# A fused transformer block on one core: the second half of x's columns is scaled and added by GpSimd at both residuals

## The chip, the cores and the metric

The kernel runs on one core of one Trainium2 chip. The metric is the device time of one execution in microseconds (us), as the median of several runs; lower is better. The core's engines run side by side and meet at semaphores: TensorE (PE in the rows; its weight loads are PEld), VectorE (DVE), ScalarE (ACT), GpSimd (POOL), and SyncE (SP), which here only issues transfers.

## The reference

Two transformer blocks, one after the other, on x of 256 tokens by 2048 columns, all in float32. Cut to what matters here:

```python
# first block
h = rmsnorm(x, pre_mix_g);  proj = h @ w_in            # attention of two kinds follows
mix = concat([o_a, o_b]) @ w_out                       # 2048 x 2048
x = x + rmsnorm(mix, post_mix_g)                       # residual 1
h = rmsnorm(x, pre_ffn_g)
u = causal_dwconv(h @ w_up, conv_w, conv_b)            # 2048 x 11264
y = (gelu(gate) * val) @ w_down                        # 5632 x 2048
x = x + rmsnorm(y, post_ffn_g)                         # residual 2
# second block
h = rmsnorm_2(x, norm_mix);  ... = split(h @ w_in_2)   # the first group of columns is gla_q, gla_k
...                                                    # three mixers, w_out_2, cross attention
return rmsnorm_2(x, final_norm)
```

where `rmsnorm(x, g) = x * rsqrt(mean(x*x) + EPS) * g`, row by row.

## The kernel before, in words

**Tiling.** The 256 tokens are two blocks (`b` = 0, 1) of 128 rows, one row to a partition. `x_tok` holds x so, 128 x 2 x 2048 float32. A projection needs its activations with the columns on the partitions, so `x_tok` is turned by TensorE, 128 x 128 at a time: 16 chunks `c` of 128 columns, each from both blocks. ScalarE copies a turned chunk out of PSUM as `hT_hi` (times the norm's gain), VectorE writes the rest of its precision as `hT_lo`. Weights come in pieces of 2 chunks' rows by 512 columns (512 KB); SyncE loads a piece into one of 4 slots of `raw`, ScalarE rounds it to `w_hi` (L566), VectorE takes the difference `w_lo` (L1117), and TensorE multiplies hi by hi, hi by lo and lo by hi (L1947 to L1949). A group of 8 pieces makes 512 output columns. `split(u)` is the step of ScalarE or VectorE for piece `u`.

**Order.** Nothing is scheduled by a program: every engine has its list of instructions written out in the code, with waits on semaphores. `side(j)` is what an engine does between pieces `j` and `j + 1` of a group.

**The two residuals.** Both have the same form. After the last group of w_out (or w_down), the result times its gain stands in `work` (or `y_tok`), and ScalarE has summed the squares. VectorE makes the factor of each row (`total_squares`, `rstd`: L1176, L1160, L1162, with a root on ScalarE, L624, between) and then adds: `onto_x_rows` (L1445; `onto_rows`, L1553, at the second) does x += factor * work for 1024 columns of one block in one instruction and counts up `x_added`. There are four such instructions at each residual:

```python
onto_x_rows(0, (0, 1))      # first half of the columns, both blocks
f_chunks(range(2))          # hT_lo of chunks 0, 1 (L1454)
onto_x_rows(1, (0,))        # second half, block 0
f_chunks(range(2, 4))
onto_x_rows(1, (1,))        # second half, block 1
f_chunks(range(4, 8))
```

TensorE meanwhile issues 24 small matmuls (`stay_warm`, L2011), waits for `x_added` 1, issues 8 more, waits for `x_added` 2, turns chunks 0 to 7 (L2263; L2302 at the second residual), and starts the next group (w_up, or gla_qk) on chunks 0 and 1 as soon as their `hT_lo` is there. In `f_side(0)`, behind that group's first piece (chunks 0 and 1), it waits for `x_added` 4 and turns chunks 8 to 11; in `f_side(1)`, behind chunks 2 and 3, it turns chunks 12 to 15. The second residual's `x_side` is the same with `x_added` 8. The factor of the following norm is applied late, on the outputs, so only the sum of squares of x has to come later: ScalarE's `f_squares(0)` squares the first half behind its 8 copies, `f_squares(1)` the second half in `f_side(2)`.

**GpSimd** has constants at the start, four multiplies at L513 in the attention, a few transfers, and four at L549 near the end. Behind `mm_done` of w_down it issues, at the second residual, five transfers (L521 to L525) and makes tables (L526 to L540) that VectorE's `level_masks` (L1595 on) and TensorE's `gate_mm` (L2336) read.

Of the kernel before, what the change touches and what calls it, by code (L numbers as in the profile page):

```python
# [20 lines left out]
ALU = mybir.AluOpType  # L21
# [3 lines left out]
P = 128  # L25
# [89 lines left out]
def build(nc, A, out):  # L115
    with ExitStack() as ctx:
# [68 lines left out]
        with ExitStack() as scope:  # L185
# [91 lines left out]
        gain_loaded, y_scaled, x_added = sem("gain_loaded"), sem("y_scaled"), sem("x_added")  # L277
# [17 lines left out]
        mem_loaded, hsq_done, hsum_done, hmean, hroot, hrstd, hscaled, hgated = [  # L295
            sem(n) for n in ("mem_loaded", "hsq_done", "hsum_done", "hmean", "hroot", "hrstd", "hscaled", "hgated")]
# [172 lines left out]
        def _(pool):  # L469
# [46 lines left out]

            pool.wait_ge(mm_done, FIRST_PIECE[GROUP["w_down"][0]])
            pool.dma_start(ffn_gain[:, :], A["post_ffn_g"][0].partition_broadcast(P)).then_inc(gain_loaded, 16)

            pool.wait_ge(mm_done, FIRST_PIECE[GROUP["gla_qk"][0]])  # L520
# [32 lines left out]
        def _(act):  # L553
# [268 lines left out]
            def f_squares(c):  # L822
                for b in range(NB):
                    act.wait_ge(x_added, 1 + 2 * c + b)
                    square(x_tok[:, b, c * D // 2:(c + 1) * D // 2], part_sq[:, b, c:c + 1], squares, junk[:, 0:D // 2])
# [65 lines left out]
            def x_squares_of(c):  # L891
                for b in range(NB):
                    act.wait_ge(x_added, 5 + 2 * c + b)
                    square(x_tok[:, b, c * D // 2:(c + 1) * D // 2], part_sq[:, b, c:c + 1], squares, junk2[:, 0:D // 2])
# [213 lines left out]
        def _(dve):  # L1108
# [365 lines left out]
            onto_x_rows(1, (0,))  # L1474
            f_chunks(range(2, 4))
            onto_x_rows(1, (1,))
# [108 lines left out]
            onto_rows(1, (0,))  # L1585
            x_chunks(range(2, 4))
            onto_rows(1, (1,))
# [356 lines left out]
        def _(pe):  # L1944
# [322 lines left out]
            def f_side(j):  # L2267
                if j == 0:
                    pe.wait_ge(x_added, 4)
                    pe.wait_ge(banks_free, evacuated(GROUP["w_out"][-1]))  # L2270
                    f_chunks(range(8, 12))
                if j == 1:
                    pe.wait_ge(loT_done, 2 * KC + 4)
                    f_chunks(range(12, 16))
# [31 lines left out]
            def x_side(j):  # L2306
                if j == 0:
                    pe.wait_ge(x_added, 8)
                    pe.wait_ge(banks_free, evacuated(GROUP["w_down"][3]))
                    x_chunks(range(8, 12))  # L2310
                if j == 1:
                    pe.wait_ge(loT_done, 3 * KC + 4)
                    x_chunks(range(12, 16))
# [6 lines left out]
            for n in (5, 6):  # L2320
                stay_warm(7, 8)
                pe.wait_ge(x_added, n)
# [231 lines left out]
```

## Time and profile before

| | us |
|---|---|
| median of 3 runs (lowest to highest) | 1639.31 (1638.73 to 1639.33) |
| the profiled execution, its own time | 1638.54 |
| its span, first to last instruction | 1636.7 |
| TensorE busy | 1620.3 (99%), 11092 matmuls |
| VectorE busy | 1016.6 (62%) |
| ScalarE busy | 864.5 (53%) |
| GpSimd busy | 25.5 (2%), 51 instructions |
| granted TensorE clock, mean | 0.998 |
| HBM read | 291.53 MB, 179 GB/s over the span |

The profiled execution's own time is 1.8 us above its span, and 0.77 us under the median. A row of the timeline reads: start, duration, engine, line, operation, output<-input, xcount for neighbours merged into one row, and in brackets how long the engine had been idle before and what ended that. Neighbours on one engine overlap a little in the records (one starts while the other drains), so a merged row is shorter than the sum of its parts. Residual 1 is at 345 us, residual 2 at 1074 us.

### The profile page before, as it was taken

The numbers are of one execution on the slowest core, as the hardware profiler recorded it, in microseconds if no ns is written. First come the engines' busy times: TensorE is split into PE (matmuls) and PEld (weight loads), VectorE is DVE, ScalarE is ACT, GpSimd is POOL, SyncE is SP. The second block draws the span as 40 slices with busy tenths as digits, with TensorE's granted clock in tenths as the row PEclk, the third lists the DMA queues.
The fourth block names the chain that finished last, engine by engine and source line by source line (L and its number), as shares of the span: only waits on it lengthen the run. The fifth ranks groups of instructions, "written<-read, shape, count | busy, mean of one in ns | idle before, by whom it ended". The sixth has DMA issues, their size and how long they took to land.

```text
span 1636.7 us, 28082 instructions
## 1 busy us (share of the span) xinstructions
PE 1620.3 (99%) x11092; PEld 1478.2 (90%) x11092; DVE 1016.6 (62%) x1386; ACT 864.5 (53%) x1218; POOL 25.5 (2%) x51
## 2 busy tenths in 40 slices
PE   9999999999999999999999999999999999999997
PEld 9999988889999999999988888888998888898896
DVE  5556576566666767776664444475665555776556
ACT  6455476455554455555454344364443795655545
POOL 2000010000000000000000000010000000000000
PEclk9999999999999999999999999999999999999999
DMA  8655534645666666656675666665656557555561
GB/s 266 178 163 151 154 117 150 192 148 170 198 197 205 193 193 192 190 183 190 192 234 184 185 214 189 177 186 142 194 168 181 154 158 241 187 173 177 173 192 75
DMA packets 155598, 294.86 MB, mean 180 GB/s; under 512 B 13460, under 2 KB 16200, under 8 KB 154872
## 3 DMA queue, kind: packets, MB, share of 16 engines
q1 hardware_dynamic: 154632, 289.76, 57.9%
q0 software_dynamic: 848, 3.90, 0.7%
q8 instruction: 60, 0.98, 0.2%
q14 instruction: 26, 0.21, 0.0%
q10 hardware_dynamic: 32, 0.01, 0.0%
HBM read 291.53 MB, written 2.10 MB: 179 GB/s over the span
## 4 chain that ended last, share of the span: by engine, by line
PE 96%; DVE 2%; ACT 1%; DMA 0%; issue 0%; POOL 0%; DVEq 0%; SPq 0%; ACTq 0%
PE bank L1947 30%; PE bank L1949 30%; PE bank L1948 30%; PE upper L2109 1%; PE upper L2129 1%; PE upper L2363 1%; PE bank L2149 0%; PE bank L2150 0%; PE bank L2148 0%; DVE w_lo L1117 0%; PE upper L2407 0%; DVE x_tok L1445 0%; DMA raw<-in_w_in 0%; PE upper L2455 0%; PE upper L2490 0%
## 5 line engine op out<-in xcount | busy, mean ns | idle before, releaser
L1117 DVE TENSOR_TENSOR w_lo<-raw,w_hi 128x1024 fp32r<-128x1024 f32 (+2 forms) x548 | 656.9, 1210 | 483.8 <-ACT w_hi L566 479.7
L566 ACT ACTIVATE w_hi<-raw 128x1024 fp32r<-128x1024 f32 (+2 forms) x548 | 566.5, 1047 | 526.1 <-PE bank L1949 512.4
L1947 PE MATMUL bank<-hT_hi,w_hi 128*128 128x256 f32 x2176 | 604.9, 278 | 2.2 <-DVE hT_lo L1454 0.6
L1948 PE MATMUL bank<-hT_lo,w_hi 128*128 128x256 f32 x2176 | 602.0, 277 | 0.0
L1949 PE MATMUL bank<-hT_hi,w_lo 128*128 128x256 f32 x2176 | 602.0, 277 | 0.0
L1947 PEld LDWEIGHTS bank<-hT_hi,w_hi 128*128 128x128 f32 x2176 | 408.7, 188 | 3.9 <-issue 3.1
L1948 PEld LDWEIGHTS bank<-hT_lo,w_hi 128*128 128x128 f32 x2176 | 409.0, 188 | 0.1
L1949 PEld LDWEIGHTS bank<-hT_hi,w_lo 128*128 128x128 f32 x2176 | 408.8, 188 | 0.0
L1947 PE MATMUL bank<-w_hi,hT_hi 128*128 128x512 f32 (+1 forms) x640 | 249.3, 390 | 0.0
L1949 PE MATMUL bank<-w_hi,hT_lo 128*128 128x512 f32 (+1 forms) x640 | 246.2, 385 | 0.0
L1948 PE MATMUL bank<-w_lo,hT_hi 128*128 128x512 f32 (+1 forms) x640 | 245.9, 384 | 0.0
L1949 PEld LDWEIGHTS bank<-w_hi,hT_lo 128*128 128x128 f32 x640 | 120.1, 188 | 24.2
L1947 PEld LDWEIGHTS bank<-w_hi,hT_hi 128*128 128x128 f32 x640 | 120.2, 188 | 23.7 <-issue 0.7
L1948 PEld LDWEIGHTS bank<-w_lo,hT_hi 128*128 128x128 f32 x640 | 120.3, 188 | 22.8
L1949 PE MATMUL bank<-w_hi,g_lo 128*128 128x512 f32 x352 | 137.0, 389 | 0.0
L1948 PE MATMUL bank<-w_lo,g_hi 128*128 128x512 f32 x352 | 137.0, 389 | 0.0
L1947 PE MATMUL bank<-w_hi,g_hi 128*128 128x512 f32 x352 | 136.9, 389 | 0.0
L1949 PEld LDWEIGHTS bank<-w_hi,g_lo 128*128 128x128 f32 x352 | 66.1, 188 | 13.8
L1948 PEld LDWEIGHTS bank<-w_lo,g_hi 128*128 128x128 f32 x352 | 66.1, 188 | 13.7
L1947 PEld LDWEIGHTS bank<-w_hi,g_hi 128*128 128x128 f32 x352 | 66.1, 188 | 13.7
L1490 DVE SCALAR_TENSOR_TENSOR cv_val<-bank,coef,cv_val 128x255 f32<-128x255 f32 (+1 forms) x88 | 36.3, 475 | 22.1 <-ACT cv_val L844 22.1
L1490 DVE SCALAR_TENSOR_TENSOR cv_gate<-bank,coef,cv_gate 128x255 f32<-128x255 f32 (+1 forms) x88 | 36.3, 475 | 22.1 <-ACT cv_gate L844 22.1
(406 smaller groups left out, 1200.6 us busy)
## 6 DMA issues: line engine op xcount, KB each, us to landing
raw<-in_w_in SPq DMA_DIRECT2D x180, 512.0 KB, 4.2
raw<-in_w_up SPq DMA_DIRECT2D x176, 512.0 KB, 4.4
raw<-in_w_down SPq DMA_DIRECT2D x80, 512.0 KB, 4.6
raw<-in_w_out SPq DMA_DIRECT2D x64, 512.0 KB, 4.1
raw<-in_w_xkv SPq DMA_DIRECT2D x16, 512.0 KB, 4.4
raw<-in_w_down SPq DMA_DIRECT2D x16, 256.0 KB, 3.1
raw<-in_w_xq SPq DMA_DIRECT2D x8, 512.0 KB, 3.7
raw<-in_w_xo SPq DMA_DIRECT2D x8, 512.0 KB, 3.7
```

Source lines behind the costliest of these rows:

```text
L566: act.activation(w_hi[:, s, at:at + n], raw[:, s, 0:n], ACT.Copy).then_inc(hi_ready, 1)
L1117: dve.tensor_tensor(w_lo[:, s, at:at + n], raw[:, s, 0:n], w_hi[:, s, at:at + n].bitcast(F32), ALU.subtract).then_inc(lo_ready, 1)
L1490: ins = dve.scalar_tensor_tensor(out=cv[:, ft, back:S], in0=ps[:, 0:S - back], scalar=coef[:, e, tap, ft:ft + 1], in1=cv[:, ft, back:S], o ...
L1947: pe.matmul(o, l_hi, r_hi, start=start, stop=False, skip_group_check=True)
L1948: pe.matmul(o, l_hi, r_lo, start=False, stop=False, skip_group_check=True)
L1949: return pe.matmul(o, l_lo, r_hi, start=False, stop=stop, skip_group_check=True)
L2109: ins = pe.matmul(bank[4 + t][:, lo:hi], q, k, start=b == 0, stop=swa, skip_group_check=True)
L2129: ins = pe.transpose(bank[turned_bank(p) + t][:, c * P:(c + 1) * P], probs[:, p % 2, t, c * P:(c + 1) * P], ident[:, :])
L2363: ins = pe.matmul(bank[4 + 2 * b + h % 2][:, t * P:(t + 1) * P], src[po:po + HD, 1, t, b * P:(b + 1) * P], src[po:po + HD, 0, t, qb * P:(q ...
```

## The change

At both residuals VectorE does only the first half of the columns: the two later instructions of `onto_x_rows(1, ...)` and of `onto_rows(1, ...)` go. GpSimd does the second half, in ranges of 512 columns (`c` = 2, 3): for each range a multiply in place of `work` (or `y_tok`) for each block, then an add into `x_tok` for each block, so 8 instructions at each residual. They start at the same semaphore as VectorE's first half (`rstd_ready`). TensorE waits for `x_late` 2 (first range) before it turns chunks 8 to 11, and for `x_late` 4 before chunks 12 to 15, where it had one wait for `x_added` 4. ScalarE's squares of the second half wait for `x_late` 4. The second residual is alike (`x_late` 6 and 8), and there GpSimd's five transfers and tables come behind its 8 instructions. The numbers of `x_added` that later waits use shift with it.

```diff
@@ GpSimd
+            def late_columns(rows, k, n):
+                pool.wait_ge(rstd_ready, n)
+                for c in (2, 3):
+                    for b in range(NB):
+                        part = rows[b][:, c * W:(c + 1) * W]
+                        pool.tensor_tensor(part, part, st(k)[:, b:b + 1].broadcast_to([P, W]), ALU.mult).then_inc(late_scaled, 1)
+                    for b in range(NB):
+                        late[0] += 1
+                        pool.wait_ge(late_scaled, late[0])
+                        pool.tensor_tensor(x_tok[:, b, c * W:(c + 1) * W], rows[b][:, c * W:(c + 1) * W],
+                                           x_tok[:, b, c * W:(c + 1) * W], ALU.add).then_inc(x_late, 1)
+            late = [0]
+            late_columns([work[:, b, :] for b in range(NB)], 2, 3)
+
             pool.wait_ge(mm_done, FIRST_PIECE[GROUP["w_down"][0]])
             pool.dma_start(ffn_gain[:, :], A["post_ffn_g"][0].partition_broadcast(P)).then_inc(gain_loaded, 16)
 
+            late_columns(y_tok, 4, 5)
             pool.wait_ge(mm_done, FIRST_PIECE[GROUP["gla_qk"][0]])
...
@@ ScalarE: f_squares, and x_squares_of with 8 and 3
-                    act.wait_ge(x_added, 1 + 2 * c + b)
+                    if c:
+                        act.wait_ge(x_late, 4)
+                    else:
+                        act.wait_ge(x_added, 1 + b)
...
@@ VectorE
             onto_x_rows(0, (0, 1))
             f_chunks(range(2))
-            onto_x_rows(1, (0,))
             f_chunks(range(2, 4))
-            onto_x_rows(1, (1,))
             f_chunks(range(4, 8))
...
             onto_rows(0, (0, 1))
             x_chunks(range(2))
-            onto_rows(1, (0,))
             x_chunks(range(2, 4))
-            onto_rows(1, (1,))
             split(FIRST_PIECE[GROUP["gla_qk"][0]] + SLOTS - 2)
             x_chunks(range(4, 8))
...
@@ TensorE: f_side, and x_side with 6 and 8
                 if j == 0:
-                    pe.wait_ge(x_added, 4)
+                    pe.wait_ge(x_late, 2)
                     pe.wait_ge(banks_free, evacuated(GROUP["w_out"][-1]))
                     f_chunks(range(8, 12))
                 if j == 1:
                     pe.wait_ge(loT_done, 2 * KC + 4)
+                    pe.wait_ge(x_late, 4)
                     f_chunks(range(12, 16))
```

The order of instructions on VectorE around residual 1, before (L1445 adds onto x, L1454 makes `hT_lo`, L1514 copies the convolution's coefficients, L1117 is the split of a weight piece):

```order
L1162 RECIPROCAL stat<-stat 128x2
L1445 SCALAR_TENSOR_TENSOR x_tok<-work,stat,x_tok 128x1024 x2
L1454 SCALAR_TENSOR_TENSOR hT_lo<-upper,gains,hT_hi 128x256 x2
L1445 SCALAR_TENSOR_TENSOR x_tok<-work,stat,x_tok 128x1024
L1454 SCALAR_TENSOR_TENSOR hT_lo<-upper,gains,hT_hi 128x256 x2
L1445 SCALAR_TENSOR_TENSOR x_tok<-work,stat,x_tok 128x1024
L1454 SCALAR_TENSOR_TENSOR hT_lo<-upper,gains,hT_hi 128x256 x4
L1514 COPY coef<-conv 128x16 x2
L1117 TENSOR_TENSOR w_lo<-raw,w_hi 128x1024 x2
```

and with the change (the same code lines, numbered 23 higher, and 21 higher for the coefficients):

```order
L1185 RECIPROCAL stat<-stat 128x2
L1468 SCALAR_TENSOR_TENSOR x_tok<-work,stat,x_tok 128x1024 x2
L1477 SCALAR_TENSOR_TENSOR hT_lo<-upper,gains,hT_hi 128x256 x8
L1535 COPY coef<-conv 128x16 x2
L1140 TENSOR_TENSOR w_lo<-raw,w_hi 128x1024 x2
L1477 SCALAR_TENSOR_TENSOR hT_lo<-bank,gains,hT_hi 128x256 x4
```

The two single adds between the chunks are gone; `hT_lo` of chunks 0 to 7 follows without a break. The first two adds stay where they were.

GpSimd's list with the change, from the transfer of residual 1's gain to the first tables of the second block (L523 multiplies, L527 adds):

```order
L515 DMA mix_gain<-in_post_mix_g 128x2048
L523 TENSOR_TENSOR work<-work,stat 128x512 x2
L527 TENSOR_TENSOR x_tok<-work,x_tok 128x512 x2
L523 TENSOR_TENSOR work<-work,stat 128x512 x2
L527 TENSOR_TENSOR x_tok<-work,x_tok 128x512 x2
L534 DMA y_all<-in_post_ffn_g 128x2048
L523 TENSOR_TENSOR y_all<-y_all,stat 128x512 x2
L527 TENSOR_TENSOR x_tok<-y_all,x_tok 128x512 x2
L523 TENSOR_TENSOR y_all<-y_all,stat 128x512 x2
L527 TENSOR_TENSOR x_tok<-y_all,x_tok 128x512 x2
L538 DMA gate_up<-in_w_gla_gate_up 16x256
L539 DMA gate_up<-in_w_gla_gate_up 16x256
```

Before, the transfers of `mix_gain`, `y_all` and `gate_up` stood behind one another with nothing between them.

## Rows read from the trace of the kernel before

**Rows 1.** page, the chain that ended last: share of the span by engine

```profile
PE 96%; DVE 2%; ACT 1%; DMA 0%; issue 0%; POOL 0%; DVEq 0%; SPq 0%; ACTq 0%
```

**Rows 2.** waits of TensorE: line <- whom, us in total, times, longest

```profile
PE upper L2011 <- DVE x_tok L1445: 1.1, 1, 1.1
...
PE bank L1947 <- DVE hT_lo L1454: 0.6, 1, 0.6
```

**Rows 3.** timeline of VectorE, residual 1

```profile
345.25 0.17 DVE L1162 RECIPROCAL stat<-stat 128x2 f32<-128x2 f32 x1 [0.33 <-ACT stat L624]
345.45 2.48 DVE L1445 SCALAR_TENSOR_TENSOR x_tok<-work,stat,x_tok 128x1024 f32<-128x1024 f32 x2
...
350.34 1.28 DVE L1445 SCALAR_TENSOR_TENSOR x_tok<-work,stat,x_tok 128x1024 f32<-128x1024 f32 x1
...
352.32 1.28 DVE L1445 SCALAR_TENSOR_TENSOR x_tok<-work,stat,x_tok 128x1024 f32<-128x1024 f32 x1
```

**Rows 4.** timeline of TensorE and ScalarE, residual 1

```profile
353.15 0.28 PE L1948 MATMUL bank<-hT_lo,w_hi 128*128 128x256 f32 x1
353.26 0.28 PE L1949 MATMUL bank<-hT_hi,w_lo 128*128 128x256 f32 x1
353.65 1.09 PE L2263 MATMUL bank<-ident,x_tok 128*128 128x128 f32 x8
...
357.41 1.04 PE L2263 MATMUL upper<-ident,x_tok 128*128 128x128 f32 x8
...
353.89 1.99 ACT L566 ACTIVATE w_hi<-raw 128x1024 fp32r<-128x1024 f32 x2
```

**Rows 5.** timeline of VectorE and GpSimd, attention, 214 to 221 us

```profile
214.28 0.17 DVE L1362 RECIPROCAL stat<-stat 128x2 f32<-128x2 f32 x1 [1.16 <-ACT stat L753]
214.37 1.20 DVE L1117 TENSOR_TENSOR w_lo<-raw,w_hi 128x1024 fp32r<-128x1024 f32 x1
...
215.49 2.06 DVE L1117 TENSOR_TENSOR w_lo<-raw,w_hi 128x1024 fp32r<-128x1024 f32 x1
...
214.53 1.94 POOL L513 TENSOR_TENSOR work<-work,stat 128x512 f32<-128x512 f32 x1 [191.34 <-DVE stat L1362]
...
214.53 3.92 POOL L513 TENSOR_TENSOR work<-work,stat 128x512 f32<-128x512 f32 x2 [191.34 <-DVE stat L1362]
...
218.41 2.03 POOL L513 TENSOR_TENSOR work<-work,stat 128x512 f32<-128x512 f32 x2
```

**Rows 6.** VectorE by line and form, 150 to 214 us: xcount | busy, mean ns

```profile
L1117 DVE TENSOR_TENSOR w_lo<-raw,w_hi 128x1024 fp32r<-128x1024 f32 x17 | 20.8, 1226 | 24.1 <-ACT w_hi L566 24.1
```

**Rows 7.** timeline of VectorE and TensorE, residual 2

```profile
1074.64 2.48 DVE L1553 SCALAR_TENSOR_TENSOR x_tok<-y_all,stat,x_tok 128x1024 f32<-128x1024 f32 x2
...
1082.71 1.22 DVE L1117 TENSOR_TENSOR w_lo<-raw,w_hi 128x1024 fp32r<-128x1024 f32 x1
...
1082.55 0.28 PE L1949 MATMUL bank<-hT_hi,w_lo 128*128 128x256 f32 x1
1082.85 1.09 PE L2302 MATMUL bank<-ident,x_tok 128*128 128x128 f32 x8
...
1086.61 1.03 PE L2302 MATMUL upper<-ident,x_tok 128*128 128x128 f32 x8
```

**Rows 8.** windows of residual 1: us, busy by engine, then granted clock (PEclk)

```profile
342.90:347.98 5.08, 3.85 (x33) 2.96 (x32) 4.36 (x7) 1.58 (x5) 0.00 (x0) 1.00 0.44 136
347.98:350.57 2.59, 1.97 (x16) 1.76 (x17) 1.02 (x3) 1.90 (x6) 0.00 (x0) 1.00 0.00 0
```

**Rows 9.** timeline of GpSimd, VectorE and TensorE, second block: the tables and their readers

```profile
1072.55 0.52 POOL L521 DMA_DIRECT2D gate_up<-in_w_gla_gate_up  x1 [238.96 <-PE bank L1949]
...
1077.47 0.29 POOL L540 TENSOR_SCALAR_AFFINE_SELECT tri_neg<-tri_neg 128x128 f32<-128x128 f32 x1
...
1104.46 0.29 DVE L1595 TENSOR_TENSOR xor_s<-xor_s,xor_t 128x128 int32<-128x128 int32 x1
...
1119.31 1.13 PE L2336 MATMUL upper<-gate_up,inter 33*128 33x256 f32 x4
```

More of the change, by code:

```diff
@@ L276, in build @@
                              "probs_T", "probsT_copied", "pv_done", "out_done")]
-        gain_loaded, y_scaled, x_added = sem("gain_loaded"), sem("y_scaled"), sem("x_added")
+        gain_loaded, x_added, x_late, late_scaled = sem("gain_loaded"), sem("x_added"), sem("x_late"), sem("late_scaled")
         sq_first, mul_first, sums_ready = sem("sq_first"), sem("mul_first"), sem("sums_ready")
@@ L294, in build @@
             sem(n) for n in ("sgu_sq", "sgu_mean", "sgu_root", "sgu_rstd", "sgu_vn", "sguT_done", "sguT_ready", "sgu_mixed", "sgu_done")]
-        mem_loaded, hsq_done, hsum_done, hmean, hroot, hrstd, hscaled, hgated = [
-            sem(n) for n in ("mem_loaded", "hsq_done", "hsum_done", "hmean", "hroot", "hrstd", "hscaled", "hgated")]
+        mem_loaded, hsq_done, hsum_done, hmean, hroot, hrstd, hscaled = [
+            sem(n) for n in ("mem_loaded", "hsq_done", "hsum_done", "hmean", "hroot", "hrstd", "hscaled")]
         xs_done, xmax_done, xneg_done, xexp_done, xrecip_done, xnorm_done, xpT_done, xpT_copied, xo_done, xo_hi, xo_lo = [
@@ L892, in x_squares_of @@
                 for b in range(NB):
-                    act.wait_ge(x_added, 5 + 2 * c + b)
+                    if c:
+                        act.wait_ge(x_late, 8)
+                    else:
+                        act.wait_ge(x_added, 3 + b)
                     square(x_tok[:, b, c * D // 2:(c + 1) * D // 2], part_sq[:, b, c:c + 1], squares, junk2[:, 0:D // 2])
@@ L2307, in x_side @@
                 if j == 0:
-                    pe.wait_ge(x_added, 8)
+                    pe.wait_ge(x_late, 6)
                     pe.wait_ge(banks_free, evacuated(GROUP["w_down"][3]))
@@ L2312, in x_side @@
                     pe.wait_ge(loT_done, 3 * KC + 4)
+                    pe.wait_ge(x_late, 8)
                     x_chunks(range(12, 16))
@@ L2319, in _ @@
             stay_warm(7, 16)
-            for n in (5, 6):
+            for n in (3, 4):
                 stay_warm(7, 8)
```

## Prediction, made before the changed kernel ran

> **What bounds the kernel now.** The chain that ended last is read first: 96% of it is TensorE's own instructions [rows 1], which is busy 1620.3 of 1636.7 us. So work that leaves VectorE is worth nothing in itself; only where TensorE stands still can a change to VectorE's list move the time. Those places are in the waits of TensorE. Two belong to residual 1: 1.1 us in which it waits for L1445 to add the first block, and 0.6 us for the first `hT_lo` [rows 2]; residual 2 has the same pair. The chain there is: factor (L1162) ready at 345.42, then two adds of 1024 columns until 347.93 [rows 3], then the turning of the first chunks, their copies `hT_hi` and `hT_lo`, and the first product. Each 0.1 us by which the second add ends later is 0.1 us for the kernel.
>
> The third place is shorter than the list of waits shows. Products in this stretch start 0.11 us apart (353.15, 353.26), but from the last of chunk 1 to the turning of chunk 8 it is 0.39 us, and the turning starts at 353.65 [rows 4], as the fourth add ends: 352.32 + 1.28 = 353.60 [rows 3]. So 0.28 us are lost to the wait for `x_added` 4. At residual 2 the same step is 1082.55 to 1082.85, 0.30 us [rows 7], and 0.19 are lost. From there TensorE runs at its pace; chunks 12 to 15 are turned at 357.41 [rows 4] and at 1086.61 [rows 7].
>
> **What goes.** The third and fourth add leave VectorE, 1.2 us each behind one another. The fourth one's wait goes, if the first GpSimd range is in time: -0.28 and -0.19. The rest of the 2.4 us only lets `hT_lo` of chunks 2 to 7 come earlier, which nothing waits for: chunk 2 is wanted behind the turning at 353.65, and its `hT_lo` was made from 351.6 on, behind the third add (350.34 + 1.28), two microseconds ahead. That is costed at nothing; the cover is chunks 0 and 1, 2.7 us of products.
>
> **What it costs the two adds that stay.** This is the term that decides. GpSimd now starts on the same semaphore as VectorE's first add. The trace has one place where GpSimd multiplies beside VectorE's work on two SBUF inputs: at 214 us [rows 5]. There the first split (L1117, 214.37, 1.20 us) is undisturbed, GpSimd's first multiply starts at 214.53 and takes 1.94 us, the second split starts at 215.49 and takes 2.06, the second multiply takes 3.92 - 1.91 = 2.01, and the last two, beside instructions that read PSUM, 2.03 for both. Alone a split of this form takes 1.226 us [rows 6]. The reading: they take turns, whole instructions at a time. The multiply waits for split 1 to end, split 2 waits for multiply 1 (2.06 - 1.23 = 0.83 us), multiply 2 waits for split 2. I take this for the adds of the residual: VectorE's first add starts 0.03 us behind the factor (345.42 to 345.45) [rows 3], GpSimd started 0.08 behind its own (214.45 to 214.53) [rows 5], so VectorE is first, GpSimd second, and VectorE's second add third. It ends 0.83 us later, at 348.76, and with it all of TensorE's work behind: +0.83 at each residual. The bounds: 0, if these adds hold or do not need what the splits need (no row shows an add of this form beside GpSimd), and 1.03 + 0.83 = 1.9, if GpSimd is first. I take the middle one, because the queue of this row (VectorE, GpSimd, VectorE, each ready while the other runs) is the queue of the residual.
>
> The Trainium skill, "SBUF — State Buffer", section "Who interferes with whom", speaks against the change: a VectorE instruction with two SBUF inputs and a GpSimd one that reads SBUF exclude each other, and the second to issue blocks fully. For the splits this trace agrees (2.06 against 1.23). That it holds for any VectorE instruction with two SBUF inputs, these adds among them, no row here shows; by it the term is the 0.83.
>
> **Whether GpSimd is in time.** In the row the second multiply ended 0.9 us behind VectorE's second split (218.45 against 217.55), and the two free ones follow 1.0 us apart [rows 5]. So at residual 1: VectorE's second add ends 348.76, GpSimd's second multiply 349.65, and six more at 1.0 bring the two adds of the first range to 351.7 and those of the second to 355.7. Wanted are they at 353.37 + 0.83 = 354.2 and at 357.41 + 0.83 - 0.28 = 357.96: room of 2.5 and 2.3 us. `hT_lo` reads PSUM and one SBUF input; L513's last two ran at 1.0 beside such work. The next splits (two SBUF inputs) wait for ScalarE's `w_hi` from 353.89 [rows 4] on, plus 0.83 plus 1.0, so they begin as GpSimd ends. Cost 0.
>
> At residual 2 all is the same, counted from 1074.64 + 2.48 + 0.83 = 1077.95 [rows 7]: the first range is in at 1080.85, wanted at 1083.5. But here VectorE has a split between chunks 3 and 4 (1082.71 before, [rows 7]); without 2.4 us of adds and 0.83 later it asks at 1081.1, takes a turn of 1.2 from GpSimd's sixth, and the next split may take one from its eighth. So the second range is in between 86.1 and 87.2 (1080.85 + 4 + one or two turns of 1.2), wanted at 1086.61 + 0.83 - 0.19 = 1087.25. Just in time: 0, and up to 0.5 if an add is a little dearer than a multiply. That VectorE's splits wait up to 1.0 us for a turn is covered: each piece is split two to three pieces (over 5 us) ahead of its products.
>
> For the price of an add no row stands: L513 and L549 multiply by one number per row. Bounds are 1.0 (free) and 2.01 (the longest of rows 5); I take 1.0, as both read two SBUF operands and write one. The Trainium skill, "GPSIMD Engine Reference", section "3.1 Elementwise — side-by-side cycle accounting", gives 4497 ns for an add of 2048 float32 a row, a quarter of which is 1.12. By it, four adds would cost 0.5 us more at each residual, which moves the sum only at residual 2, by some 0.4.
>
> **What GpSimd's queue holds behind it.** At residual 2 five transfers and the tables took 1072.55 to 1077.76; they now begin at some 1087 and end at 1092. Their readers are VectorE at 1104.46 and TensorE's `gate_mm` at 1119.31 [rows 9]: 12 us and more. Cost 0; without that cover they would cost what they are late. Behind residual 1 only a transfer that waits until 833 us. ScalarE's squares of the second half come behind its copies of chunks 8 to 15, so behind the turning at 357.96: not earlier than the last add.
>
> **Sum.** 0.83 x 2 - 0.28 - 0.19 = +1.2 us on the profiled execution's 1638.54, 1639.7. That execution lies 0.77 under the median of the runs, 1639.31; on the median the forecast is **1640.5 us**. About 0.2% (3.3 us) is what a measurement of this kernel can tell from no change, so 1636.0 to 1642.6 is "the same".
>
> **Rivals.**
> *No turn is lost.* The adds do not collide with GpSimd, or VectorE keeps its place for both. Then only -0.47 stays: 1638.8. For it: no row shows this form beside GpSimd. Against: the split in rows 5 did lose its place. Chance 0.2.
> *GpSimd is first.* Its start was 0.08 behind a factor, VectorE's 0.03, a margin of 0.05 us. If it wins, both adds wait, 1.9 in place of 0.83: +2 x 1.9 - 0.47 = +3.3, 1642.6, on the edge of "slower". Chance 0.1.
> *GpSimd's adds are slow, and TensorE waits at chunks 12 to 15.* This one ends slower. Room is 2.3 us at residual 1 and 0.1 to 1.2 (say 0.7) at residual 2; four adds stand ahead of the second range. At 2.01 an add they are 4.0 later: 1.7 + 3.3 more, 1645.5. It decides "slower" (2.1 us more) from about 1.64 us an add. For it: GpSimd's two rows over 1.9. Against: both of those waited for VectorE, and the rest is 1.03. Chance 0.09.
> *TensorE's clock falls.* TensorE now stands still for 0.83 us more ahead of chunk 0. With 3.85 busy of 5.08 us and 1.97 of 2.59 the granted clock stayed at 1.00, the upper level of 2.4 GHz [rows 8]; if it went to 1.2 GHz from there until chunks 0 and 1 are through, some 4.7 us of work (1.97 and 2.7) would double at one or both residuals: 1645 to 1650. Chance 0.03.
>
> The forecast keeps 0.58. **Range** 1638.4 to 1642.6: it takes in the first two rivals and leaves out the last two and a bit, under 0.2. Faster by over 0.2% has no case; 0.01 for what I did not see. Slower: half of "GpSimd first", most of the slow adds, the clock: 0.13. Same: 0.86.
>
> **What would show it.** Right: at both residuals VectorE's second add takes about 2.1 us, GpSimd's first two multiplies 1.9 to 2.0, its last add of residual 1 ends near 356; the turning of chunk 0 starts 3.4 us behind the factor (2.56 before); no gap ahead of chunk 8. Wrong: the two adds still 2.48 together (first rival); a GpSimd start ahead of VectorE's (second); a wait of TensorE for GpSimd of over 0.5 us, or adds of over 1.6 (third); PEclk under 1.00 at 350 us (fourth). A time outside 1638.4 to 1642.6, or a shift that does not lie within 15 us of the two residuals, would mean that I read the wrong place.

## The result, and the profile after

The changed kernel takes 1642.81 us (median of 18 runs, 1641.18 to 1644.92), the kernel before 1639.16 (18 runs, 1638.51 to 1640.25): 3.65 us more, a ratio of 1.0023 (95%: 1.0016 to 1.0031). That is slower, by little more than the 0.2% that was called the limit, and 0.2 us outside the range. The profiled execution took 1641.79 us, 3.25 more than the one before.

The page of the changed kernel shows almost nothing of it: TensorE is as busy as before, and its clock's mean is 0.998.

```profile
PE 1620.0 (99%) x11092; PEld 1478.4 (90%) x11092; DVE 1018.2 (62%) x1382; ACT 865.2 (53%) x1218; POOL 48.8 (3%) x67
...
PE 96%; DVE 2%; ACT 1%; DMA 0%; issue 0%; POOL 0%; SPq 0%; ACTq 0%; DVEq 0%
```

The waits of TensorE show it. The lines are numbered 17 to 23 higher than in [rows 2]; L2030 are the small matmuls, L2282 and L2322 the turning at residual 1 and 2.

```profile
PE upper L2030 <- DVE x_tok L1468: 2.0, 1, 2.0
PE upper L2030 <- DVE x_tok L1574: 2.0, 1, 2.0
...
PE upper L2282 <- DVE x_tok L1468: 0.9, 1, 0.9
PE upper L2322 <- DVE x_tok L1574: 0.9, 1, 0.9
```

The wait for the first add was 1.1 us and is 2.0; a wait for the second one, 0.9 us ahead of the turning, is new. No wait of TensorE names one of GpSimd's new instructions; the one wait that names GpSimd (L566, near the end, 1.4 us in all) was 1.4 us before the change too. The timelines of VectorE and GpSimd at residual 1 tell why (start, us; the answer to [rows 3]):

```profile
345.79 0.17 DVE L1185 RECIPROCAL stat<-stat 128x2 f32<-128x2 f32 x1 [0.33 <-ACT stat L641]
346.00 4.15 DVE L1468 SCALAR_TENSOR_TENSOR x_tok<-work,stat,x_tok 128x1024 f32<-128x1024 f32 x2
...
354.91 2.13 DVE L1535 COPY coef<-conv 128x16 f32<-128x16 f32 x2
357.19 2.36 DVE L1140 TENSOR_TENSOR w_lo<-raw,w_hi 128x1024 fp32r<-128x1024 f32 x2
...
346.04 3.02 POOL L523 TENSOR_TENSOR work<-work,stat 128x512 f32<-128x512 f32 x2 [87.83 <-DVE stat L1185]
...
352.46 2.05 POOL L523 TENSOR_TENSOR work<-work,stat 128x512 f32<-128x512 f32 x2
354.46 2.55 POOL L527 TENSOR_TENSOR x_tok<-work,x_tok 128x512 f32<-128x512 f32 x2
```

The two adds take 4.15 us, not the 2.48 of [rows 3] and not the forecast 3.3. In narrower windows the merged rows come apart (two adds, then GpSimd's second multiply):

```profile
346.00 2.17 DVE L1468 SCALAR_TENSOR_TENSOR x_tok<-work,stat,x_tok 128x1024 f32<-128x1024 f32 x1
...
348.09 2.06 DVE L1468 SCALAR_TENSOR_TENSOR x_tok<-work,stat,x_tok 128x1024 f32<-128x1024 f32 x1
...
347.05 2.02 POOL L523 TENSOR_TENSOR work<-work,stat 128x512 f32<-128x512 f32 x1
```

One add alone takes 1.28 [rows 3]. The reading is that each has waited for a multiply. GpSimd's first multiply, which starts at 346.04 and is over at 347.05, went ahead of VectorE's first add; its second (347.05, 2.02 us) then waited for that add, and VectorE's second add waited for it.

TensorE's timeline at residual 1 carries this on (the answer to [rows 4]; the three turnings are those of chunks 0 to 7, 8 to 11 and 12 to 15):

```profile
348.22 1.05 PE L2030 MATMUL upper<-ones 128*128 128x256 bf16 x8 [1.97 <-DVE x_tok L1468]
350.20 1.97 PE L2282 MATMUL upper<-ident,x_tok 128*128 128x128 f32 x16 [0.93 <-DVE x_tok L1468]
352.79 0.36 PE L1966 MATMUL bank<-hT_hi,w_hi 128*128 128x256 f32 x1 [0.63 <-DVE hT_lo L1477]
...
355.58 0.28 PE L1968 MATMUL bank<-hT_hi,w_lo 128*128 128x256 f32 x1
355.70 1.03 PE L2282 MATMUL bank<-ident,x_tok 128*128 128x128 f32 x8
...
359.32 1.04 PE L2282 MATMUL upper<-ident,x_tok 128*128 128x128 f32 x8
```

The wait ahead of chunk 8 is gone: the turning at 355.70 starts 0.12 us behind the product before it, in step with the products. Residual 2 is the same picture (answer to [rows 7] and [rows 9]; its two splits are dearer by one turn, 3.03 for 2.36):

```profile
1076.35 4.14 DVE L1574 SCALAR_TENSOR_TENSOR x_tok<-y_all,stat,x_tok 128x1024 f32<-128x1024 f32 x2
...
1087.54 3.03 DVE L1140 TENSOR_TENSOR w_lo<-raw,w_hi 128x1024 fp32r<-128x1024 f32 x2 [1.02 <-ACT w_hi L583]
...
1085.81 2.54 POOL L527 TENSOR_TENSOR x_tok<-y_all,x_tok 128x512 f32<-128x512 f32 x2
...
1093.62 0.29 POOL L557 TENSOR_SCALAR_AFFINE_SELECT tri_neg<-tri_neg 128x128 f32<-128x128 f32 x1
...
1089.75 1.03 PE L2322 MATMUL upper<-ident,x_tok 128*128 128x128 f32 x8
```

**One yardstick for all kernels.** What happened ahead of a residual shifts every start in it (here the factor of residual 1 is 0.54 us later than before; at 214 us, where nothing of the change has run, it is 0.60 already). So each kernel is measured by its own factor: the end of RECIPROCAL is zero, and the table gives the length of VectorE's pair of adds, and when the turning of chunk 0 and of chunk 12 starts. From chunk 12 on TensorE runs at its pace, unless its clock falls there, so the last column, summed over both residuals and compared with before, is what a kernel loses up to that point. Residual 1 / residual 2, in us:

| kernel | pair of adds | turning of chunk 0 | turning of chunk 12 | sum against before |
|---|---|---|---|---|
| before | 2.48 / 2.48 | 2.56 / 2.57 | 11.99 / 12.00 | |
| after | 4.15 / 4.14 | 4.24 / 4.23 | 13.36 / 13.43 | +2.80 |
| e1_wait_for_adds | 2.48 / 2.48 | 2.57 / 2.57 | 12.75 / 14.69 | +3.45 |
| e2_memset_ahead | 3.27 / 3.27 | 3.35 / 3.35 | 12.55 / 13.27 | +1.83 |
| e3_scrap_multiplies | 3.26 / 3.27 | 3.35 / 3.35 | 12.78 / 12.78 | +1.57 |
| e4_scrap_memsets | 2.48 / 2.48 | 2.57 / 2.56 | 12.01 / 11.92 | -0.06 |
| e5_more_warm | 4.14 / 4.14 | 4.23 / 4.22 | 13.43 / 13.35 | +2.79 |
| e6_tiny_memset_ahead | 3.26 / 3.26 | 3.35 / 3.35 | 12.46 / 13.17 | +1.64 |
| a_changed_again | 4.14 / 4.14 | 4.23 / 4.23 | 14.14 / 13.85 | +4.00 |
| b3_narrow_adds | four adds of 512: 2.74 | 1.72 / 1.72 | 10.78 / 10.78 | -2.43 |
| b3_narrow_again | four adds of 512: 2.74 | 1.73 / 1.73 | 10.87 / 10.77 | -2.35 |
| b5_narrow_less_warm | four adds of 512: 2.74 | 1.50 / 1.50 | 10.60 / 10.69 | -2.70 |

TensorE's clock, of which more below, fell in the profile of a_changed_again at both residuals and in that of e6 at the second, and these two sums hold it; in that of e1 it fell at the second residual behind chunk 12, outside the sum.

The change adds 1.66 us to the pair at each residual and gets 0.3 back at one and 0.2 at the other: +2.80. The medians show +3.65. Two questions follow: is the 1.66 really a matter of turns, and of who is first; and where are the other 0.9 us?

### The profile page after: what moved, and what is told of

The parts are those of the page before. It is cut to its first block, busy times and chain, and to the rows that moved or that the text cites. A ratio compares the mean times of both kernels' runs of the same rounds, so it can differ in the third digit from the quotient of the medians.

```text
span 1639.9 us, 28096 instructions
## 1 busy us (share of the span) xinstructions
PE 1620.0 (99%) x11092; PEld 1478.4 (90%) x11092; DVE 1018.2 (62%) x1382; ACT 865.2 (53%) x1218; POOL 48.8 (3%) x67
## 4 chain that ended last, share of the span: by engine, by line
PE 96%; DVE 2%; ACT 1%; DMA 0%; issue 0%; POOL 0%; SPq 0%; ACTq 0%; DVEq 0%
PE bank L1966 30%; PE bank L1968 30%; PE bank L1967 30%; PE upper L2128 1%; PE upper L2148 1%; PE upper L2384 1%; PE bank L2169 0%; PE bank L2168 0%; PE bank L2167 0%; DVE w_lo L1140 0%; PE upper L2428 0%; DMA raw<-in_w_in 0%; DVE x_tok L1468 0%; DVE x_tok L1574 0%; PE upper L2476 0%
```

## The experiments

**The theories.** *Turns, GpSimd first*: the two engines exclude each other for whole instructions, and GpSimd's multiply got ahead of VectorE's first add. Its rivals: the two share a data path and both run slower; the wait for the factor holds VectorE up for some other reason; or it is the data (the multiplies work on columns of the tile that VectorE reads).

### GpSimd starts only when both adds are done

```diff
@@ after: late_columns, both residuals (cut: the calls pass n = 2 and 4 in place of 3 and 5)
-                pool.wait_ge(rstd_ready, n)
+                pool.wait_ge(x_added, n)
```

> The changed kernel, but GpSimd starts only when VectorE has done both its adds (x_added 2 and 4 in place of rstd_ready). Theory (whole-instruction turns, and GpSimd's multiplies went ahead of both adds): the two adds take 2.5 us together again, the turning of chunk 0 is 2.56 us behind the factor as before the change. But GpSimd's 8 instructions (1.0 each multiply, 1.25 each add) end 11.6 us behind the factor at the earliest, 12.8 to 14.0 with one or two turns for VectorE's splits, where chunks 12 to 15 want them at 11.7: a wait of TensorE for GpSimd of 0.5 to 2.3 us appears at each residual, 1640 to 1643. Rival (the loss comes from the chain of GpSimd's results being late, not from the adds): the time stays at the changed kernel's 1642.8 or gets worse, and the adds take 4.1 us whatever GpSimd waits for.

Measured: 1642.95 us (7 runs, 1642.45 to 1644.81) against 1638.73 of the kernel before, ratio 1.0028 (1.0016 to 1.0039). The pair is 2.48 again and chunk 0 is turned 2.57 behind the factor, as before the change. VectorE still waits for the same factor, so that wait isn't what held it up. GpSimd's first two multiplies are the whole cause of the 1.66. But the kernel is no faster, because GpSimd is now late. Timeline of e1_wait_for_adds:

```profile
355.16 3.51 POOL L527 TENSOR_TENSOR x_tok<-work,x_tok 128x512 f32<-128x512 f32 x2
...
355.62 4.13 DVE L1140 TENSOR_TENSOR w_lo<-raw,w_hi 128x1024 fp32r<-128x1024 f32 x2 [1.32 <-ACT w_hi L583]
...
358.82 1.07 PE L2282 MATMUL upper<-ident,x_tok 128*128 128x128 f32 x8 [0.91 <-POOL x_tok L527]
...
1085.59 3.87 DVE L1140 TENSOR_TENSOR w_lo<-raw,w_hi 128x1024 fp32r<-128x1024 f32 x2 [1.01 <-ACT w_hi L583]
...
1086.12 4.46 POOL L527 TENSOR_TENSOR x_tok<-y_all,x_tok 128x512 f32<-128x512 f32 x2
...
1090.73 1.13 PE L2322 MATMUL upper<-ident,x_tok 128*128 128x128 f32 x8 [2.60 <-DVE hT_lo L1583]
```

Its last adds now meet VectorE's splits, with which they take turns (two splits 4.13 and 3.87 us, 2.36 undisturbed; two adds 4.46, 2.55 undisturbed), and TensorE waits 0.91 us at residual 1 and 2.60 at residual 2 ahead of chunks 12 to 15. The last wait is put down to `hT_lo`, but what TensorE wants of it there, chunks 0 to 3, was done by 1081.83; GpSimd's adds end at 1090.58, 0.15 us ahead of the turning. Here the name in the brackets is wrong, and the end times are right. Behind this longest wait TensorE's clock falls as well (windows of e1_wait_for_adds, the third number from the right is the granted clock):

```profile
1092.00:1094.00 2.00, 2.00 (x11) 2.00 (x10) 1.82 (x5) 0.96 (x3) 2.00 (x6) 0.50 0.63 155
```

In this profile the time from the second factor to the end is 4.2 us longer than before, of which chunk 12 explains 2.69; the rest, 1.5, is what is left for the fall. So e1's profiled run, 1644.12, has more in it than late adds.

### A short write ahead of the first multiply

If the order is decided within some hundredths of a microsecond, a tiny delay of GpSimd should turn it round.

```diff
@@ after: late_columns, both residuals (e2: 128 floats a row; e6: one float a row)
                 pool.wait_ge(rstd_ready, n)
+                pool.memset((junk_d if n == 3 else junk2_d)[:, 0:256].bitcast(F32), 0.0)
```

> The changed kernel, with a memset of 128 float32 a row (unused tile) as GpSimd's first instruction behind rstd_ready, so that its first multiply starts some 0.15 us later and clearly behind VectorE's first add. Theory that the earlier of the two has the turn: VectorE's first add is undisturbed, only the second loses its turn, the pair takes 3.3 us in place of 4.15, the time falls by 2 x 0.83 to 1641.1. Rival (GpSimd always goes ahead of an add that is already under way, or both are slowed in parallel): the pair stays at 4.1 us and the time at 1642.8.

> The changed kernel, with a memset of a single float32 a row ahead of GpSimd's first multiply, so that it starts less than 0.1 us later (0.15 with the larger memset, which was enough; without one GpSimd started 0.04 behind VectorE's add and was first all the same). Theory (a narrow race for the first turn): at 0.08 to 0.1 behind, VectorE is first, the pair of adds takes 3.3 us, 1640.5 to 1641. Rival (what helped was the memset itself, its 0.2 us of writing in the first add's time): the pair stays at 4.15 us, 1642.8.

Measured: e2 1640.53 us (11 runs, 1639.38 to 1641.38) against 1638.73 of the kernel before, ratio 1.0010 (1.0001 to 1.0020); e6 1641.34 (11 runs, 1639.82 to 1642.05) against 1639.27, ratio 1.0011 (1.0002 to 1.0020). Timeline of e2_memset_ahead:

```profile
345.80 3.27 DVE L1469 SCALAR_TENSOR_TENSOR x_tok<-work,stat,x_tok 128x1024 f32<-128x1024 f32 x2
...
345.83 0.20 POOL L520 MEMSET junk_d<- 128x128 f32 x1 [87.81 <-DVE stat L1186]
345.99 3.98 POOL L524 TENSOR_TENSOR work<-work,stat 128x512 f32<-128x512 f32 x2
...
1088.76 1.07 PE L2323 MATMUL upper<-ident,x_tok 128*128 128x128 f32 x8 [0.65 <-POOL x_tok L528]
```

and of e6_tiny_memset_ahead:

```profile
346.06 3.26 DVE L1469 SCALAR_TENSOR_TENSOR x_tok<-work,stat,x_tok 128x1024 f32<-128x1024 f32 x2
...
346.08 0.10 POOL L520 MEMSET junk_d<- 128x1 f32 x1 [87.80 <-DVE stat L1186]
346.14 4.08 POOL L524 TENSOR_TENSOR work<-work,stat 128x512 f32<-128x512 f32 x2
```

This is the picture that was forecast: the pair takes 3.27, GpSimd's first two multiplies 3.98 (3.02 in after), so VectorE is first and only its second add waits. One extra instruction of 0.10 us, with the multiply's record 0.08 us behind the add's in place of 0.04, saves 0.88 us at each residual. A data path that both share evenly would not care about the order; turns do. GpSimd is later by the turn that it lost, and at residual 2 TensorE waits 0.65 us for it at chunk 12 (e2), the place where the forecast had the least room. e6's sum of 1.64 is made up otherwise: GpSimd isn't waited for at chunk 12, but at residual 2 the clock fell while TensorE turned chunks 0 to 7 (3.62 us in place of 1.97), and chunk 12 comes 0.71 us later than at residual 1.

### The multiplies without the change, and writes without reads

Both start from the kernel before, whose four adds stay on VectorE; GpSimd does something of no use on a scrap tile as soon as the factor is ready (and VectorE's copy of the coefficients waits for it, at residual 1). Not shown in the cut: e3 clears the scrap tile once ahead of each residual, the first time at 271 us, and in e4 each write waits for the one before it.

```diff
@@ before: GpSimd, behind the factor (e3)
+                pool.wait_ge(rstd_ready, n)
+                for b in range(NB):
+                    part = scrap[:, b * W:(b + 1) * W]
+                    pool.tensor_tensor(part, part, st(k)[:, b:b + 1].broadcast_to([P, W]), ALU.mult)
@@ before: the same place (e4)
+                pool.wait_ge(rstd_ready, n)
+                for b in range(8):
+                    pool.memset(scrap[:, b % 2 * W:b % 2 * W + W], 0.0)
```

> The kernel before, all adds on VectorE, but GpSimd does two multiplies of 128x512 on a tile nobody reads at rstd_ready of both residuals (and clears that tile once ahead of it). Theory (turns, whatever the data): VectorE's first two adds take 4.15 us in place of 2.48, +1.67 at each residual, +3.3, 1642.5. Rival (the conflict is about the tiles both work on, work, y_tok and x_tok, or about GpSimd's adds): the pair stays at 2.5 us, 1639.2.

> The kernel before, but GpSimd does eight memsets of 128x512 on a tile nobody reads from rstd_ready on, at both residuals. They write SBUF and read nothing. Theory that only GpSimd's reads collide with VectorE's second SBUF input: the pair of adds stays at 2.48 us and the time at 1639.2. Rival (any GpSimd instruction on SBUF takes a turn): each add waits for a memset of 0.3 to 0.5 us, the pair takes 3.0 to 3.5 us, the time 1640.2 to 1641.2.

Measured: e3 1641.51 us (11 runs, 1639.56 to 1641.92) against the same 1638.73, ratio 1.0012 (1.0003 to 1.0021); e4 1639.23 (11 runs, 1638.11 to 1639.61), ratio 1.0001 (0.9991 to 1.0010). Timeline of e3_scrap_multiplies:

```profile
347.14 3.26 DVE L1458 SCALAR_TENSOR_TENSOR x_tok<-work,stat,x_tok 128x1024 f32<-128x1024 f32 x2
...
347.26 4.05 POOL L525 TENSOR_TENSOR junk_d<-junk_d,stat 128x512 f32<-128x512 f32 x2 [75.18 <-DVE stat L1175]
```

and of e4_scrap_memsets:

```profile
345.71 2.48 DVE L1454 SCALAR_TENSOR_TENSOR x_tok<-work,stat,x_tok 128x1024 f32<-128x1024 f32 x2
...
345.74 4.60 POOL L521 MEMSET junk_d<- 128x512 f32 x8 [87.80 <-DVE stat L1171]
```

A multiply on a tile that VectorE doesn't touch costs it a turn all the same, so it isn't the rows that both work on. Both still read the column of factors, `stat`, but in [rows 5] the split that lost its turn and in e1 GpSimd's adds that met the splits read no `stat`, so it isn't that either. But the expectation for e3, two turns and 4.15 us, was missed: the multiply's record starts 0.12 us behind the add's here, and one turn is lost, 3.26 us. Why this multiply starts later than the one of the changed kernel (0.12 against 0.04) isn't known. Eight writes over the whole length of the pair (4.60 us) cost nothing, so it isn't that GpSimd is awake at that time, nor its writing. The Trainium skill, "SBUF — State Buffer", section "Who interferes with whom", says that a VectorE instruction with two SBUF inputs contends with a GpSimd one that reads SBUF and not with one that only writes it; e3 against e4 agrees (3.26 against 2.48), now for this form of add too.

e3 is 2.78 us over its kernel before, and its residuals explain 1.57. In its profile another 1.7 us lie ahead of residual 1 (its factor is at 347.11, before it was at 345.42). They come from the first 24 us of the kernel, where TensorE waits for `hT_lo` at 9.36 and at 23.49, 1.8 us in all (before: one wait, 0.5), and ScalarE waits 2.52 us for a piece of `w_in` at 20.00 (0.77 before). That is 250 us ahead of the first instruction that e3 adds. So the 1.7 us have nothing to do with turns; why that piece came late is open, and no second profile of e3 was taken. In the profiles of the other kernels the same factor lies between 0.02 us earlier and 0.7 later than in the one of before, so up to that much of any single profile says nothing about the residuals.

### The missing 0.9 us: the clock

The mean granted clock was 0.995 or 0.996 in 7 of the 18 runs of the changed kernel, and those took 1643.16 to 1644.92 us; the other 11 had 0.997 or 0.998 and took 1641.18 to 1642.94. The kernel before was run 83 times beside the experiments, and was never under 0.998. The mean is a blunt sign: in every profile here the clock also falls in the last microseconds, and the profiles of e1 and e6 have a mean of 0.998 with a fall at residual 2. A second look at the changed kernel was to catch a run with the low clock, and a kernel with more of the small matmuls was to prevent it:

```diff
@@ after: TensorE, ahead of each of the two waits for an add, both residuals (e5)
-                stay_warm(7, 8)
+                stay_warm(7, 24 if n == 1 else 15)
```

> The changed kernel itself once more, on the chip and in the rounds of the three others, so that they have it beside them. Theory of the race for the first turn: mostly 4.15 us a pair; median 1642 to 1643; some runs with a mean clock of 0.996 or less.

> The changed kernel, with TensorE's idle time at the residuals filled: 24 in place of 8 small matmuls ahead of the wait for the first add, 15 in place of 8 ahead of the second. Background: over its runs the changed kernel's mean granted clock was 0.995 or 0.996 in 7 of 18, with 1643.2 to 1644.9 us in them, 0.997 or 0.998 in the rest with 1641.2 to 1642.9; the kernel before had 0.998 or 0.999 in all 29. Theory (the longer standstill of TensorE, 1.97 and 0.93 us with little between, lets the granted clock fall in some runs): no run under 0.997, the median falls to 1642.0 to 1642.4 and the upper runs are gone, the adds still take 4.15 us. Rival (the low clocks have nothing to do with the residuals): a third of the runs still lies at 0.996 or under, and the median stays at 1642.8.

Measured, against 1639.27 of the kernel before: a_changed_again 1643.70 us (11 runs, 1641.55 to 1644.70), ratio 1.0025 (1.0016 to 1.0034), with 0.995 or 0.996 in 5 of the 11 and 0.997 in 3 more, and so above the 1642 to 1643 that was expected; e5 1641.91 (11 runs, 1641.06 to 1642.45), ratio 1.0017 (1.0008 to 1.0026), with the clock at 0.998 or 0.999 in every run. Windows of a_changed_again (us, busy by engine, then the granted clock):

```profile
348.00:350.00 2.00, 1.05 (x8) 0.70 (x8) 2.00 (x2) 0.00 (x0) 2.00 (x2) 1.00 0.00 0
350.00:352.00 2.00, 1.62 (x9) 1.63 (x10) 0.32 (x1) 0.72 (x2) 2.00 (x2) 0.67 0.00 0
352.00:354.00 2.00, 2.00 (x11) 2.00 (x10) 1.85 (x5) 1.96 (x6) 2.00 (x3) 0.50 0.00 0
354.00:356.00 2.00, 2.00 (x19) 2.00 (x18) 2.00 (x6) 1.91 (x5) 2.00 (x3) 0.98 0.00 0
...
1082.00:1084.00 2.00, 2.00 (x11) 2.00 (x10) 0.26 (x1) 1.12 (x3) 2.00 (x3) 0.50 0.00 0
```

of e6_tiny_memset_ahead:

```profile
1080.00:1082.00 2.00, 2.00 (x11) 2.00 (x10) 1.00 (x3) 1.85 (x5) 2.00 (x2) 0.50 0.00 0
```

and the turning of chunks 0 to 7 in the timeline of a_changed_again:

```profile
350.38 3.42 PE L2282 MATMUL upper<-ident,x_tok 128*128 128x128 f32 x16 [0.93 <-DVE x_tok L1468]
```

There TensorE had stood still for 1.96 us, run eight small matmuls in 1.05, and stood still for 0.93 more. Then the clock goes from 1.00 to 0.50 (the 1.2 GHz level) while it turns the chunks, and comes back by 354 to 356. The turning takes 3.42 us in place of 1.97; part of that was idle time in after, so chunk 12 comes 0.78 us later at residual 1 (14.14 against 13.36) and 0.42 later at residual 2. The mean of this execution is 0.997, with a fall at both residuals; the six runs at 0.995 among the first 18 have a median of 1644.3 us against 1642.2 of the eight at 0.998, so there it goes with some 2 us. No profile of such a run exists. With the longer fill of e5 both idle stretches are short:

```profile
347.86 1.81 PE L2030 MATMUL upper<-ones 128*128 128x256 bf16 x15 [0.22 <-DVE x_tok L1468]
349.84 1.97 PE L2282 MATMUL upper<-ident,x_tok 128*128 128x128 f32 x16 [0.17 <-DVE x_tok L1468]
```

e5 is 2.64 us over the kernel before on the same chip, and its residuals say 2.79: this accounts for it within 0.15. In the same comparison the kernel as changed is 4.43 over before, 1.8 above e5. In its first 18 runs, taken apart from e5's, it was 3.65 over before, 1.0 above e5's 2.64. So of the 3.65 us some 2.7 are turns, and what is left, about 1, is put down to the clock, which falls in a part of the executions only: in at least 7 of the first 18 by the means of 0.995 and 0.996, and in up to 10 if those at 0.997 count. The profile with which the result came had none of it: there the clock is 1.00 in every window of both stretches.

### A version that beats both

The waits that the change was about are ahead of the first turning, where nothing but the pair of adds stands. They should become shorter if the first chunks need less of the add: VectorE keeps everything, in ranges of 512 columns of both blocks, and TensorE turns each four chunks when their range is in.

```diff
@@ before: VectorE, residual 1 (b3; residual 2 alike)
-            onto_x_rows(0, (0, 1))
+            onto_x_rows(0, 1, (0, 1))      # ranges of 512 columns: from, to
+            onto_x_rows(1, 2, (0, 1))
             f_chunks(range(2))
-            onto_x_rows(1, (0,))
+            onto_x_rows(2, 3, (0, 1))
             f_chunks(range(2, 4))
-            onto_x_rows(1, (1,))
+            onto_x_rows(3, 4, (0, 1))
@@ TensorE
-            f_chunks(range(8))
+            f_chunks(range(4))
+            pe.wait_ge(x_added, 4)
+            f_chunks(range(4, 8))
@@ b5: b3, and the fill between the first two adds cut
-                stay_warm(7, 8)
+                stay_warm(7, 8 if n == 1 else 4)
```

> A version without GpSimd, from the kernel before: VectorE's adds at both residuals in ranges of 512 columns, the first range of both blocks first, then the second (in the 1.6 us in which VectorE waited for the first chunks anyway), then the hT_lo of chunks 0 and 1, the third range, chunks 2 and 3, the fourth; TensorE turns chunks 0 to 3 behind the first range and waits for each further range apart. If what bounds the residual is the time from the factor to the first turned chunk, that falls from 2.5 to 1.3 us: -1.2 at each residual, and the wait ahead of chunk 8 goes, -0.2 to -0.3: 2.8 to 3.0 us faster in all, 1636. If instead VectorE's total of adds bounds it, or each instruction's fixed cost eats the gain (four more instructions), the time stays within 0.5 us of the kernel before.

> The version with VectorE's adds in ranges of 512 columns, with 4 in place of 8 small matmuls between the first and the second add. There the turning of chunk 0 began 1.72 us behind the factor, as the 8 small matmuls had been issued, 0.27 us behind the end of the second add (347.88 against 347.61), so they had become the end of the wait. Theory: with 4 the turning starts 1.45 to 1.5 us behind the factor, 0.2 to 0.25 us at each residual, 0.4 to 0.5 in all, 1636.5. Rival: the clock falls in some runs, as it did in the changed kernel, and the median rises by up to 1 us.

> The version with 8 small matmuls once more, in the same rounds: 2.2 to 2.6 us faster than the kernel before.

Measured: b3 1636.94 us (11 runs, 1636.49 to 1637.52) against 1639.27, ratio 0.9985 (0.9976 to 0.9994), and in its repetition 1636.91 (11 runs, 1636.15 to 1638.45) against 1638.62, ratio 0.9990 (0.9981 to 0.9999); b5 1636.04 (11 runs, 1635.70 to 1637.08) against the same 1638.62, ratio 0.9985 (0.9976 to 0.9994). So b3 gained 2.3 us and then 1.7, less than the 2.8 to 3.0 and the 2.2 to 2.6 that were expected; the eight small matmuls, which had not been reckoned with, are a part of it. Timeline of b3_narrow_adds:

```profile
346.19 2.74 DVE L1445 SCALAR_TENSOR_TENSOR x_tok<-work,stat,x_tok 128x512 f32<-128x512 f32 x4
...
347.00 1.05 PE L2013 MATMUL upper<-ones 128*128 128x256 bf16 x8 [0.56 <-DVE x_tok L1445]
347.88 2.19 PE L2265 MATMUL upper<-ident,x_tok 128*128 128x128 f32 x16
```

and of b5_narrow_less_warm:

```profile
347.15 1.09 PE L2265 MATMUL upper<-ident,x_tok 128*128 128x128 f32 x8
348.47 1.09 PE L2265 MATMUL upper<-ident,x_tok 128*128 128x128 f32 x8 [0.23 <-DVE x_tok L1445]
```

In b3 the eight small matmuls are the last thing ahead of the turning: chunk 0 comes 1.72 us behind the factor. With four it comes at 1.50, and now the second range is late by 0.23 us. The mean clock was 0.998 or more in all 33 runs of both, and no fall shows near the residuals in their three profiles. b5's gain over the kernel before is 2.58 us, and its residuals give 2.70. Against b3 its median is 0.87 lower where the residuals give 0.27 (0.35 by the repetition's profile); the runs don't tell what the rest is.

## Why the prediction was wrong

**What bounds the kernel, and where the change acts: right.** The chain is unchanged. At each residual the named wait for the first add grew (1.1 to 2.0 us), and a wait for the second, 0.9, stands directly behind it; the other named wait, for the first `hT_lo`, stayed at 0.6.

**What goes: right, the size a little off.** From the first product to the turning of chunk 8 it took 3.08 us before and takes 2.91 at both residuals: -0.17 at each, for the forecast -0.28 and -0.19. From chunk 8 to 12 another 0.14 and 0.06 go. In all the two residuals give back 0.54 us; 0.47 was said.

**"What it costs the two adds that stay": here it failed.** The rule that was read from [rows 5], whole instructions in turn, is borne out by every run. The failing step is the one behind it: "so VectorE is first, GpSimd second, and VectorE's second add third", from records that start 0.03 and 0.08 us behind a factor. In this kernel VectorE's record starts at 346.00, 0.04 us behind the factor, and GpSimd's at 346.04, 0.08 behind, and GpSimd had the first turn nevertheless. So the order of the starts in the records isn't the order of the turns. The term is 1.66 at each residual and not 0.83, and the difference of 1.66 for both is most of the miss of 2.3. The forecast's own order exists in e2: there VectorE is first, chunk 12 of residual 1 comes 0.56 us later than before (0.83 - 0.28 = 0.55 was forecast), that of residual 2 1.27 later (0.64 was forecast, and 0.65 is the wait for GpSimd's last add), and the kernel is 1.80 over before. The second rival had the mechanism, and priced it at 1642.6; it had been given a chance of 0.1 on a margin of 0.05 us between start records. [rows 5] could not bear that: there VectorE was in the middle of a split, and the two engines did not start from one event. The order at a common semaphore had no row at all, so nothing in the rows made one order likelier than the other, and the range ended exactly at the price of the dearer one.

**The price of that rival: 1.9 a residual, measured 1.66.** Of the first add's 2.17 us 1.28 are its own, so it waited 0.89; of the second's 2.06 it waited 0.78. The forecast had 1.03 for the first, the whole of a multiply; why it lost 0.14 less than that, no run tells.

**The clock: the mechanism was seen, and its chance was far too small.** It was priced at 4.7 us or more of work at the lower level for each fall, with a chance of 0.03. In the one profile of the changed kernel that has it, it costs 0.8 and 0.4 us at residual 1 and 2, because it lasts for only some microseconds and falls partly into the time in which TensorE would have waited for `hT_lo`; the runs at 0.995 are some 2 us longer in all. And it comes in a third of the executions at the least, in more than half of them if a mean of 0.997 counts. It hangs on the failed step as well: the standstill is 0.9 us longer at both waits (1.97 and 0.93 in place of 1.09 and none), where the forecast had only one of them longer. But e2, e3 and e6, in which only the second wait is longer (0.93), have 0.996 or 0.997 in two or three runs of 11 each, and e6's profile has the clock at 0.50 in 1080 to 1082 us: so with the forecast's single lost turn there would have been some of it too.

**Whether GpSimd is in time: right, for a price that was too low.** The free multiply costs 1.0 as in [rows 5] (two in 2.05), but the free add 1.27 (two in 2.55), for the assumed 1.0. The Trainium skill, "GPSIMD Engine Reference", section "3.1 Elementwise — side-by-side cycle accounting", gives 4497 ns for 2048 columns; the estimate from it, a quarter, was 1.12, nearer but low as well. In the changed kernel that cost nothing: since both of VectorE's adds were late, the room grew with them. GpSimd's last add ends 11.05 us behind the factor at residual 1 and 12.03 at residual 2, and chunk 12 is turned at 13.36 and 13.43. Where VectorE is on time, it does cost: 0.65 us in e2, 0.91 and 2.60 in e1. That was the third rival, and it would have been at its edge had the first forecast come true.

**What GpSimd's queue holds: right.** The tables are done at 1093.9, VectorE reads them from 1107.6 on and TensorE's `gate_mm` at 1122.5; no wait for them appeared. The splits lost one turn at residual 2 (3.03 for two) and nobody waited.

**Sum.** 2 x 1.67 - 0.54 = +2.8 are read from the profile, where the forecast had 2 x 0.83 - 0.47 = 1.2. Measured are 3.65; the rest of 0.9 has no profile of its own, and is put down to the clock by the 1.0 and 1.8 us that the changed kernel lies above e5.

## What to carry to other kernels

Ahead of moving work from VectorE to GpSimd, look at what VectorE does at the same moment: if it has instructions with two inputs in SBUF on the chain that ends last, each cost the chain up to one GpSimd instruction here (0.8 to 0.9 us), and when both are released by one semaphore the dearer order, GpSimd first, belongs inside the range. Moving the later half off VectorE gave back 0.5 us here and took 3.3; making the first range narrower, so that its reader starts earlier, gave 1.7 to 2.3 on the same engine, and 2.6 with the fill behind it cut. And where TensorE waits a microsecond or two longer in the same place, cost the granted clock too, from several executions and not from one profile. The mean clock of a run shows it only when it is well below the others'; windows of 2 us show a single fall.

## What the runs showed of the hardware

- GpSimd took the first turn when its record began 0.04 or 0.05 us behind VectorE's (after, e5, a_changed_again: pair 4.14 or 4.15 at all six profiled residuals), and the second when it began 0.08 to 0.19 behind (e6, e3, e2: 3.26 or 3.27 at all six). The same code gave the same order at every profiled residual, and one instruction of 0.10 us turned it round. Which moment in an instruction takes the turn, the records don't show.
- Very small VectorE instructions are held up just as long. The two copies of the coefficients (128x16) took 0.24 us before and 2.13 beside GpSimd's adds, one turn each; they have one input. Nobody waited for them, so it cost nothing. The Trainium skill, "SBUF — State Buffer", section "Who interferes with whom", counts a copy within SBUF among those that can take the shared ports; this is the case that agrees.
- The granted clock fell from 1.00 to 0.50 (1.2 GHz) behind idle stretches of 1.96 and 0.93 us with 1.05 of small matmuls between them (a_changed_again), at one of two residuals also behind 1.08 and 0.93 (e6), and behind one of 2.60 (e1); and it stayed at 1.00 behind the same 1.97 and 0.93 in the profile of after, and behind 1.09 and 0.93 in those of e2 and e3. In b3 and b5, with at most 0.56 ahead of the turnings, no profile has a fall there.
